# Two receptance chunks of a time-mix stage in split precision, with a new order of the work behind them

## The edit

Receptance chunks 1 and 2 become split chunks; 0 and 3 stay plain. ScalarE makes the high parts of the mixed receptance input (`rx_hi`) and of the two weight chunks, VectorE the low parts (`rx_lo`, and `receptance_low` for the weights, which GpSimd does for other chunks). Further:

- The last input mix (variant 5, for the values) comes ahead of the low parts, where it stood behind the unit keys.
- The decay ahead of each token is no longer made by a subtraction and an exponential of its own: the product with the unit keys reads the exponential of the token before, and the first token of each 64 is only negated. One full-size pass of VectorE and one of ScalarE fall away.
- The two other exponentials stand behind the copy of receptance chunk 3, where they stood behind that of chunk 1.
- `r_k` is multiplied into the small matrix of the bonus sums (`bonus_weights`), so the product of receptance and key takes two larger passes for eight small ones.
- The bonus sums stand behind half of value chunk 9, and the copy of the bonus behind the low parts of the gate weights.
- The first half of the scores waits for the scaled products alone, the second half for the bonus copy too.

Left out of the diff are the new buffers (`rx_hi`, `rx_lo`), the view `bonus_weights` and the small product that fills it.

```diff
--- before.py
+++ after.py
@@ -67,7 +67,7 @@
 RWKV_ORDER = [("rw", 0, j) for j in (5, 6, 4, 7)] + [("lora", 0, 0), ("lora", 0, 1)] + \
     [("rw", 0, j) for j in (0, 1, 2, 3, 8)] + [("lora", 0, 2)] + [("rw", 0, j) for j in (9, 10, 11)] + [("rw_o", 0, j) for j in range(4)]
 MIX1_SPLIT = [("w_in", 0, j) for j in (9, 2, 3, 10)]
-RWKV_SPLIT = [("rw", 0, j) for j in (5, 6, 7)]
+RWKV_SPLIT = [("rw", 0, j) for j in (5, 6, 7, 1, 2)]
 STAGES = [("ffn", 0), ("mix1", 0), ("ffn", 1), ("rms", 0), ("fox", 0), ("ffn", 2), ("rwkv", 0), ("ffn", 3)]
 
 
@@ -2383,6 +2387,10 @@
             eng.wait_ge(s("rw_first"), 2)
             nc.scalar.activation(lw[0:64, 0, :], psum[0:64, 0, 0:256], ACT.Tanh).then_inc(s("rw_lw"), 1)
             nc.scalar.activation(lw[64:128, 0, :], psum[64:128, 0, 256:512], ACT.Copy).then_inc(s("rw_lw"), 1)
+            for b in range(4):
+                k = slice(2 * b, 2 * b + 2)
+                eng.wait_ge(s("rw_mixed"), mixed(4, 2 * b + 1))
+                nc.scalar.activation(rx_hi[:, k, :], variant_x[0][:, k, :], ACT.Copy).then_inc(s("rw_rhi"), 1)
             eng.wait_ge(s("rw_first"), 3)
             nc.scalar.activation(lw[:, 1, :], psum[:, 1, 0:256], ACT.Sigmoid).then_inc(S["rw_lw"], 1)
             nc.scalar.activation(lw[0:96, 2, :], psum[0:96, 1, 256:512], ACT.Sigmoid).then_inc(S["rw_lw"], 1)
@@ -2391,6 +2399,8 @@
             nc.scalar.activation(gt, lw[:, 2, :], ACT.Copy).then_inc(S["rw_lw"], 1)
 
             for k in range(8):
+                if k == 4:
+                    highs.upto(CH[RW(1)])
                 if k % 2 == 0:
                     counted(eng, "rw_second", k // 2 + 1, L1)
                 b = (k // 2) % 2
@@ -2400,15 +2410,13 @@
             for j in range(4):
                 name = RW(j)
                 projected(eng, name)
-                eng.wait_ge(s("rw_kx"), 4)
                 read(nc.scalar.activation(rr[:, 2 * j:2 * j + 2, :], bank2(proj_bank(name)), ACT.Copy), name)
                 if j == 0:
-                    eng.wait_ge(s("rw_before"), 1)
-                    nc.scalar.activation(sw, sw, ACT.Exp, scale=-DECAY).then_inc(s("rw_exp"), 1)
-                if j == 1:
-                    eng.wait_ge(s("rw_before"), 2)
+                    highs.upto(CH[RW(2)])
+                if j == 3:
+                    eng.wait_ge(s("rw_before"), 8)
                     nc.scalar.activation(sw, sums, ACT.Exp, scale=DECAY).then_inc(s("rw_exp"), 1)
-                    eng.wait_ge(s("rw_exp"), 2)
+                    eng.wait_ge(s("rw_exp"), 1)
                     nc.scalar.activation(sums, sums, ACT.Exp, scale=-DECAY).then_inc(s("rw_exp"), 1)
 
             highs.upto(L2)
@@ -2558,19 +2569,40 @@
             eng.wait_ge(s("rw_root"), 1)
             steps(nc.vector.tensor_scalar(roots[:, 0:2, :], roots[:, 0:2, :], 1e-12, None, ALU.max))
             nc.vector.reciprocal(roots[:, 0:2, :], roots[:, 0:2, :]).then_inc(s("rw_unit"), 1)
-
-            eng.wait_ge(s("rw_sig"), 16)
+            mix_variant(5)
+
+            def receptance_low(j):
+
+                c = CH[RW(j)]
+                eng.wait_ge(high_made, LOWS[c] - 2)
+                eng.wait_ge(low_made, LOWS[c] - 1)
+                nc.vector.tensor_tensor(wlo[:, SLOT[c], :], raw[:, c % RAW, :], whi[:, SLOT[c], :].bitcast(F32), ALU.subtract)\
+                    .then_inc(low_made, 1)
+
+            for b in range(4):
+                k = slice(2 * b, 2 * b + 2)
+                eng.wait_ge(s("rw_rhi"), b + 1)
+                nc.vector.tensor_tensor(rx_lo[:, k, :], variant_x[0][:, k, :], rx_hi[:, k, :].bitcast(F32), ALU.subtract)\
+                    .then_inc(s("rw_rlo"), 1)
+            receptance_low(1)
             for k in range(8):
-                ins = nc.vector.tensor_scalar(rr[:, k, :], aa[:, k, :], 1.0, V_AT("k_a", k), ALU.subtract, ALU.mult)
+                eng.wait_ge(s("rw_sig"), 2 * k + 2)
+                ins = nc.vector.tensor_scalar(sums[:, k, :], aa[:, k, :], 1.0, V_AT("k_a", k), ALU.subtract, ALU.mult)
             steps(ins)
             for j in range(4):
                 k = slice(2 * j, 2 * j + 2)
-                nc.vector.scalar_tensor_tensor(out=kx[:, k, :], in0=rr[:, k, :], scalar=1.0, in1=kx[:, k, :],
+                nc.vector.scalar_tensor_tensor(out=kx[:, k, :], in0=sums[:, k, :], scalar=1.0, in1=kx[:, k, :],
                                                op0=ALU.add, op1=ALU.mult).then_inc(s("rw_kx"), 1)
-            for k in range(8):
-                ins = nc.vector.tensor_tensor_scan(sums[:, k, :], const("restart", TOK), sw[:, k, :], 0.0, ALU.mult, ALU.add)
-            steps(ins)
-            nc.vector.tensor_tensor(sw, sums, sw, ALU.subtract).then_inc(s("rw_before"), 1)
+
+            def up_to_token(tiles):
+                for k in tiles:
+                    nc.vector.tensor_tensor_scan(sums[:, k, :], const("restart", TOK), sw[:, k, :], 0.0, ALU.mult, ALU.add)\
+                        .then_inc(s("rw_before"), 1)
+
+            eng.wait_ge(s("rw_kx"), 4)
+            up_to_token((0,))
+            receptance_low(2)
+            up_to_token(range(1, 8))
             eng.wait_ge(S["rw_lw"], 6)
             nc.vector.tensor_tensor(gm_lo, lw[:, 1, :], gm_hi.bitcast(F32), ALU.subtract).then_inc(s("rw_lwlo"), 1)
             nc.vector.tensor_tensor(gt[64:96], lw[64:96, 2, :], gt[64:96].bitcast(F32), ALU.subtract).then_inc(S["rw_lwlo"], 1)
@@ -2580,21 +2612,20 @@
             kk_halves = kk.rearrange("p (i g) t -> p i g t", i=2)
             steps(nc.vector.tensor_tensor(kk_halves, kk_halves, psum[:, 2:6, :].rearrange("p g (i t) -> p i g t", i=2), ALU.mult))
             steps(nc.vector.tensor_tensor(aa, aa, kk, ALU.mult))
-            eng.wait_ge(s("rw_exp"), 1)
-            nc.vector.scalar_tensor_tensor(out=kk, in0=kk, scalar=-1.0, in1=sw, op0=ALU.mult, op1=ALU.mult).then_inc(s("rw_before"), 1)
-            mix_variant(5)
+            chunks_of = lambda v: v.rearrange("p k (c t) -> p (k c) t", c=4)
             eng.wait_ge(s("rw_exp"), 2)
+            nc.vector.tensor_scalar(chunks_of(kk)[:, :, 0:1], chunks_of(kk)[:, :, 0:1], -1.0, None, ALU.mult)
+            steps(nc.vector.scalar_tensor_tensor(out=chunks_of(kk)[:, :, 1:64], in0=chunks_of(kk)[:, :, 1:64], scalar=-1.0,
+                                                 in1=chunks_of(sums)[:, :, 0:63], op0=ALU.mult, op1=ALU.mult))
             steps(nc.vector.tensor_tensor(aa, aa, sw, ALU.mult))
             for j in range(0, 4):
                 eng.wait_ge(bank_read[proj_bank(RW(j))], PROJ[RW(j)] // 2 + 1)
             eng.wait_ge(s("rw_kx"), 4)
             eng.wait_ge(s("rw_mixed"), mixed(5, 7))
-            for k in range(8):
-                nc.vector.scalar_tensor_tensor(out=rk[:, k, :], in0=rr[:, k, :], scalar=V_AT("r_k", k), in1=kx[:, k, :],
-                                               op0=ALU.mult, op1=ALU.mult).then_inc(s("rw_rk"), 1)
+            for k in (slice(0, 4), slice(4, 8)):
+                nc.vector.tensor_tensor(rk[:, k, :], rr[:, k, :], kx[:, k, :], ALU.mult).then_inc(s("rw_rk"), 4)
             eng.wait_ge(s("rw_rk"), 8)
             steps(nc.vector.tensor_tensor(kx, kx, sw, ALU.mult))
-            eng.wait_ge(s("rw_exp"), 3)
             steps(nc.vector.tensor_tensor(rr, rr, sums, ALU.mult))
             nc.vector.tensor_copy(pc, sums.rearrange("p k (c t) -> p k c t", c=4)[:, :, :, 63]).then_inc(s("rw_scaled"), 1)
 
@@ -2612,14 +2643,14 @@
                                                          op0=ALU.mult, op1=ALU.add)
                 ins.then_inc(s("rw_scaled"), 1)
 
-            eng.wait_ge(s("rw_bonus_sum"), 1)
-            nc.vector.tensor_copy(bonus, psum[:, 4, 0:32]).then_inc(s("rw_scaled"), 1)
             eng.wait_ge(high_made, LOWS[L2] - 2)
             eng.wait_ge(low_made, LOWS[L2] - 1)
             half, below = (slice(None), SLOT[L2], slice(0, D)), (slice(32, 64), SLOT[L2], slice(D, 2 * D))
             nc.vector.tensor_tensor(wlo[half], raw[:, L2 % RAW, 0:D], whi[half].bitcast(F32), ALU.subtract)
             nc.vector.tensor_tensor(whi[below], raw[32:64, L2 % RAW, D:2 * D], whi[below].bitcast(F32), ALU.subtract)\
                 .then_inc(low_made, 1)
+            eng.wait_ge(s("rw_bonus_sum"), 1)
+            nc.vector.tensor_copy(bonus, psum[:, 4, 0:32]).then_inc(s("rw_scaled"), 1)
             centred_values(0)
 
             over8 = lambda name: const(name, 64).rearrange("p (a n) -> p a n", a=1).broadcast_to((P, 8, 64))
@@ -2883,13 +2914,13 @@
                                               start=(k, j) == (0, 0), stop=k == KT - 1, skip_group_check=True)
                 return mm
 
-            def split_by_tiles(slot, bank):
+            def split_by_tiles(slot, bank, h_hi=key_hi, h_lo=key_lo, made=lambda k: eng.wait_ge(s("rw_mixed"), 8 + k // 2 + 1)):
 
                 for k in range(KT):
-                    eng.wait_ge(s("rw_mixed"), 8 + k // 2 + 1)
+                    made(k)
                     for j in range(2):
```

(37 more changed lines are left out.)

## The program it belongs to

```python
xr, xw, xk, xv, xa, xg = [h + xx * mu[i] for i in range(6)]
r = (xr @ w_r).astype(f32)
k = (xk @ w_k).astype(f32)
v = (xv @ w_v).astype(f32)
...
kk = kk / jnp.maximum(jnp.sqrt(jnp.sum(kk * kk, axis=-1, keepdims=True)), 1e-12)
k = k * (1.0 + (a - 1.0) * k_a.astype(f32))
decay = jnp.exp(-jnp.exp(w))
...
_, ys = lax.scan(_rwkv7_step, state0, xs)
...
bonus = jnp.sum(rh * kh * r_k.astype(f32), axis=-1, keepdims=True) * vh
y = (y + bonus.reshape(b, s, d)).astype(h.dtype)
return (y * g) @ w_o, v_first
```

## Baseline

| what | value |
|---|---|
| time, median of 3 runs | 1225.54 us |
| profiled execution: its own time, its span | 1226.66 us, 1224.9 us |
| TensorE matmuls busy | 1211.5 us, 99% of the span |
| ScalarE busy, VectorE busy, GpSimd busy | 607.0, 523.5 and 778.9 us |
| share of TensorE in the chain that ended last | 94% |
| mean granted clock of TensorE, share of full speed | 1.000 |
| time mix, from its first normed rows to the first scores | 821.9 to 912.6 us of the span |

### One profiled run, no edit

How to read it: one execution, slowest core, us unless ns; L and a number is a source line. 1 busy time by engine, 2 the same in 40 slices (tenths; PEclk the granted TensorE clock), 3 DMA queues, 4 the chain that set the end, 5 groups by cost and what they waited for, 6 DMA issues and landing times.

```text
span 1224.9 us, 23270 instructions
## 1 busy us (share of the span) xinstructions
PE 1211.5 (99%) x9722; PEld 1055.7 (86%) x9722; DVE 523.5 (43%) x812; ACT 607.0 (50%) x793; POOL 778.9 (64%) x200
## 2 busy tenths in 40 slices
PE   8999999999999999999999999999999999999998
PEld 7888887788898888899988888888888998888887
DVE  4232234665433233243533332239696574332233
ACT  6544443545464445486465544455421445554543
POOL 3988880154188888766468888863015535888884
PEclk9999999999999999999999999999999999999999
DMA  7655554244255555555245555553332124555551
GB/s 295 210 199 187 189 195 159 73 174 170 71 191 208 184 202 178 202 189 182 74 143 196 184 195 190 187 186 124 138 138 71 38 92 154 181 197 200 180 203 68
DMA packets 31020, 202.01 MB, mean 165 GB/s; under 512 B 3424, under 2 KB 5344, under 8 KB 7392
## 3 DMA queue, kind: packets, MB, share of 16 engines
q1 hardware_dynamic: 28064, 196.63, 45.4%
q10 hardware_dynamic: 2880, 4.26, 1.0%
HBM read 198.79 MB, written 2.10 MB: 164 GB/s over the span
## 4 chain that ended last, share of the span: by engine, by line
PE 94%; POOL 2%; DVE 1%; issue 1%; ACT 1%; DMA 1%; SPq 0%; POOLq 0%; DVEq 0%
PE psum L353 25%; PE psum L355 13%; PE psum L344 10%; PE psum L346 10%; PE psum L345 10%; PE psum L986 6%; PE psum L999 3%; PE psum L3005 2%; POOL wlo L3384 2%; PE psum L3021 1%; PE psum L341 1%; PE psum L342 1%; PE psum L343 1%; PE psum L2975 1%; PE psum L599 1%
## 5 line engine op out<-in xcount | busy, mean ns | idle before, releaser
L3384 POOL TENSOR_TENSOR wlo<-raw,whi 128x2048 fp32r<-128x2048 f32 x160 | 736.6, 4609 | 282.2 <-ACT whi L314 237.6
L353 PE MATMUL psum<-f_both,whi 128*128 128x512 f32 x1408 | 492.2, 393 | 1.7 <-DVE wlo L699 1.7
L314 ACT ACTIVATE whi<-raw 128x2048 fp32r<-128x2048 f32 x160 | 306.3, 1915 | 218.5 <-PE psum L355 169.4
L355 PE MATMUL psum<-f_both,wlo 128*128 128x256 f32 x1408 | 393.7, 280 | 0.0
L353 PEld LDWEIGHTS psum<-f_both,whi 128*128 128x128 f32 x1408 | 264.4, 188 | 60.3 <-DVE wlo L699 2.2
L355 PEld LDWEIGHTS psum<-f_both,wlo 128*128 128x128 f32 x1408 | 264.5, 188 | 1.5
L344 PE MATMUL psum<-whi,ahi 128*128 128x512 f32 x352 | 137.4, 390 | 0.3 <-POOL wlo L3384 0.3
L346 PE MATMUL psum<-whi,alo 128*128 128x512 f32 x352 | 137.0, 389 | 0.0
L345 PE MATMUL psum<-wlo,ahi 128*128 128x512 f32 x352 | 136.9, 389 | 0.0
L909 DVE TENSOR_TENSOR psum<-psum,arena 128x512 f32<-128x512 f32 x43 | 30.1, 700 | 241.8 <-ACT arena L625 241.7
L925 DVE TENSOR_TENSOR alo<-arena,ahi 128x512 fp32r<-128x512 f32 x44 | 95.2, 2163 | 31.7 <-ACT ahi L858 31.7
(11 more groups left out here) (430 smaller groups left out, 1484.6 us busy)
## 6 DMA issues: line engine op xcount, KB each, us to landing
raw<-stream SPq DMA_DIRECT2D x182, 1024.0 KB, 4.8
con<-consts SPq DMA_DIRECT2D x1, 1376.0 KB, 14.6
x<-x_in SPq DMA_DIRECT2D x1, 1024.0 KB, 5.1
raw<-stream SPq DMA_DIRECT2D x2, 512.0 KB, 7.4
kept_x<-x ACTq DMA_DIRECT2D x1, 1024.0 KB, 3.9
x<-kept_x ACTq DMA_DIRECT2D x2, 512.0 KB, 3.9
out<-x SPq DMA_DIRECT2D x4, 256.0 KB, 2.0
arena<-gm_w_s ACTq DMA_DIRECT2D x1, 512.0 KB
```

The costliest lines, as they stand in the source:

```text
L314: nc.scalar.activation(whi[:, slot, :], raw[:, c % RAW, :], ACT.Copy).then_inc(high_made, 1)
L353: nc.tensor.matmul(psum[:, bank, :].rearrange("p (a n) -> p a n", a=2), whi[w], f_both[:, :, k, :], start=k == 0, stop=False, skip_group_c ...
L355: return nc.tensor.matmul(psum[:, bank, 0:TOK], wlo[w], f_hi[:, k, :], start=False, stop=k == KT - 1, skip_group_check=True)
L3384: nc.gpsimd.tensor_tensor(part(wlo[:, slot, :]), part(raw[:, c % RAW, :]), part(whi[:, slot, :]).bitcast(F32), ALU.subtract)\
```

## Measured

The kernel needs nearly the same time, 0.36% more.

The changed kernel takes 1229.57 us (median of 6 runs, 1229.12 to 1231.32); the kernel before takes 1225.5 us (median of 6, 1224.85 to 1226.44). The ratio of the means is 1.0036, 95% interval 1.0025 to 1.0047: slower by 4.4 us, with 3.1 to 5.8 in the interval (the medians differ by 4.1 us). The profiled execution took 1229.12 us with a span of 1227.3 us.

A forecast was written before the change was run, and what follows sets the result against it. The prediction took TensorE as the limit where the change acts: split chunks win 2.5 us, but the wait for VectorE loses more, leaving TensorE about 2.4 us late. It gave 1227.8 us, range 1223.0 to 1230.5.

The forecast's parts named there:

- The split chunks take 2.5 us from TensorE: Receptance chunks 1 and 2 on TensorE: 5.8 us each split against 7.0 plain; chunk 3 ends at 895.4, not 897.88.
- The added high and low parts cause no wait: Extra passes for the split chunks: they fit into idle time of ScalarE and VectorE, so no wait for them.
- The exponentials start after chunk 3, and the products end near 913 us: Copy, table load, two exponentials until 901.1 us, then VectorE's five passes and short copy until about 913; before, 907.3.
- the first half of the scores starts near 913 us, the second near 915.9: Scores on TensorE: first half behind VectorE's products, second behind the late bonus copy; before, 912.64 and 913.6 us.
- TensorE is then about 2.4 us late: At the second half of the scores, which waits for the bonus copy: TensorE about 2.4 us later than before.
- Behind the scores the delay stays: Work on TensorE behind the scores: as before the change, so the delay of about 2.4 us is not recovered.
- If the exponentials came earlier: Other side: 2.5 us and a 0.6 us gap ahead of the value chunk gained, 1222.5 us; faster by over 0.2%: 0.23.

## Looking back

### Why the prediction was right

The prediction said slower, at 1227.8 us with a range of 1223.0 to 1230.5; the kernel took 1229.57 us. It gave this outcome, slower by over 0.2%, a chance of 0.42: the favoured one of three, but a lean and no more. The main cause is the place of the two exponentials: ScalarE makes them only after the copy of the last receptance chunk, so VectorE's five scaled products, and behind them the scores on TensorE, start too late. With the exponentials put back behind the copy of chunk 1 and nothing else changed, the kernel took 0.9987 of the kernel before instead of 1.0036: 0.49%, 6.0 us, hang on this order. The same 0.49% came out with the two chunks plain (1.0060 against 1.0011). In the traces it is 5.0 and 6.0 us.

Point by point:

- *The split chunks take 2.5 us from TensorE, and chunk 3 ends at 895.4 us.* Right: it ended at 894.7 us in a trace in which the time mix began 0.75 us earlier. With the two chunks made plain again, and the exponentials in either place, the end of chunk 3 came 2.2 to 2.3 us later, measured from the last residual add ahead of the time mix; the whole kernel took 0.24% more (2.9 us).
- *The added high and low parts cause no wait.* Nearly right, with little to spare. The low part of chunk 2 was ready at 881.76 us, and TensorE loaded the first weights of the chunk at 881.82 us, after 0.44 us without a load (0.33 us in a run in which the low part was there in time). With the exponentials behind chunk 1 and the bonus sums spread, the matmuls themselves waited 0.23 us there.
- *The exponentials start after chunk 3, and the products end near 913 us; the first half of the scores starts near 913 us, the second near 915.9.* Right: 912.66 and 915.24 us in the trace after.
- *TensorE is then about 2.4 us late.* By the prediction's own terms it is 2.3 us (915.9 against 913.6), which is also what its 1227.8 us holds. The mechanism held: measured from that residual add, the second half of the scores starts 2.4 us later than before (94.08 us against 91.68 us, taking half of the 1.91 us of both halves). But at the first level matmuls (the first work on TensorE behind the scores and half a value chunk) the trace has 3.1 us, 99.37 against 96.29. The missing 0.7 us is that this half then ran at the lower clock: 1.64 us instead of 0.95 us. The prediction left the clock out. By these rows the full clock alone would have brought only 0.3 us of it, since VectorE's transpose, which the level matmuls need too, ended just 0.3 us ahead of them. Nor was the clock the main cause: with TensorE's waits filled by idle matmuls it stayed at full speed, and the kernel still took 1.0033 of the time before.
- *Behind the scores the delay stays.* Right: from the first level matmuls to the end, both traces take 306.7 to 306.8 us.
- *If the exponentials came earlier, the kernel would take 1222.5 us, 3 us less than before.* Too much: with them put back behind chunk 1 it took 1.6 us less. TensorE had no wait then, but its clock fell behind the block of bonus sums, and the scores and the half value chunk took 1.6 us longer than before. With the sums spread between value matmuls as well, the clock stayed up, and the kernel took 2.9 us less than before (0.9976).

Taken one after the other, the other new orders (chunks plain, exponentials behind chunk 1) cost 0.11%, the place of the exponentials another 0.49%, and the split gives 0.24% back. That these come to the measured 0.36% is arithmetic, since each is the step from one run to the next; what tests the account is that the exponentials' place costs the same with the chunks split and with them plain. (In the traces it costs 1.0 us more with them plain, about what the clock, low for longer there, costs: 1.1 us.) The 0.11% has the size of what the clock lost behind the block of bonus sums: with the exponentials behind chunk 1 and the chunks split, spreading the sums gave 0.11% back (0.9987 to 0.9976).

What stays open: the trace after shows 3.1 us of the 4.4 us by the ratio, whose interval begins at 3.1. The profiled executions differ less than the medians do, by 2.5 us against 4.1: after the change it was the fastest of the six (1229.12 us), before it lay above the median (1226.66 us). The two slowest of the six runs (1230.75 and 1231.32 us) had the lowest mean clock, 0.994, against 0.996 to 0.997 in the others; where the clock was low in them no trace shows.

### What to carry to other kernels

Before an operation is moved behind another in an engine's fixed order, follow what hangs on it: the time won on the busiest engine (2.3 us here, by the traces) is lost when a chain through two other engines begins only at its end. Leave the producers of such a chain where their inputs are ready (the sums were ready at 885.9 us, the exponentials began at 896.6), and give the later order only to work that needs it. In this kernel thin matmuls were better spread between full ones than gathered in a block: spreading them cost 0.1 us, and the clock that stayed up gave 1.6 us.

### What the runs showed of the hardware

TensorE's granted clock fell to its lower level (1.2 GHz) without a gap in TensorE's work. With the exponentials moved alone it was busy for 5.00 of 5.00 us in each stretch between 905 and 915 us, and the clock was 0.93 and 0.73 of full speed there; ahead of the fall stood 32 matmuls of 128x2 in one block. With the same 32 spread between matmuls of 128x256 it was 1.00 in both stretches. The Trainium skill, page "TensorE: Matmul & The Clock Gate", section "Part 1: The HAM clock gate", ties the lower clock to how busy the engine has recently been and lists it as the idle state. The busy column of this trace does not agree with that: by it the engine was fully busy, and the measurement decides. That column says that a matmul was always under way, though, not how full it was; how the gate itself counts such a block, no run here shows.

Short waits did not bring the clock down by themselves: in the run with idle matmuls TensorE waited 0.74 us ahead of the bonus sums, in the stretch from 905 to 910 us, and in the kernel before it stood idle for 0.59 us ahead of the value chunk, and the clock stayed at 1.00 in both.

One pass of VectorE, 128x512 with both inputs in SBUF, took 0.68 us in the kernel before and in the three kernels with early exponentials, and 1.62 to 1.63 us in the three in which it stood beside GpSimd's two 128x1024 passes; there it ended 0.5 us behind them each time. No run moved GpSimd's passes alone, so that they are the cause is likely and not shown.
